# Pairs 6 to 21 of the second up-projection as a 2x2 block product over token halves with seven products

**Trace summary.** The page is one execution under the profiler, slowest core; times in us unless marked ns, Lnnn a source line. Parts: engine busy times, 40 slices in busy tenths (PEclk is TensorE's granted clock), DMA queues, the critical chain, the costliest instruction groups (busy, mean ns, idle before and its releaser), DMA issues.

```text
span 1706.4 us, 25548 instructions
## 1 busy us (share of the span) xinstructions
PE 1660.4 (97%) x9482; PEld 1431.2 (84%) x9482; DVE 1055.1 (62%) x1673; ACT 833.6 (49%) x1388; POOL 599.8 (35%) x320
## 2 busy tenths in 40 slices
PE   7999999998999999999999999999999999999997
PEld 2777888897889999999888889986668988888886
DVE  4779977667888888888657765245774622222114
ACT  3573444776465566555334453214884533334332
POOL 0223123453234444444333423332005334444444
PEclk9999999999999999999999999999999999999998
DMA  8423223443211223333733324364214213332231
GB/s 325 144 99 105 94 100 112 130 130 136 75 61 64 87 89 100 103 102 102 284 124 124 123 96 140 124 209 155 87 57 148 88 62 99 99 99 98 87 99 62
DMA packets 71226, 197.27 MB, mean 116 GB/s; under 512 B 6322, under 2 KB 27186, under 8 KB 69826
## 3 DMA queue, kind: packets, MB, share of 16 engines
q1 hardware_dynamic: 49268, 177.29, 30.5%
q10 hardware_dynamic: 21840, 18.40, 3.8%
HBM read 187.22 MB, written 8.45 MB: 115 GB/s over the span
## 4 chain that ended last, share of the span: by engine, by line
PE 80%; DVE 12%; ACT 3%; DMA 2%; issue 1%; POOL 1%; SPq 0%; DVEq 0%; ACTq 0%; POOLq 0%
PE ps L3402 19%; PE ps L2939 18%; PE ps L3559 6%; PE ps L3491 6%; PE ps L3047 5%; PE ps L2952 3%; PE ps L2938 3%; PE ps L3488 3%; PE ps L3352 2%; PE ps L3656 2%; PE ps L3635 2%; PE ps L3669 2%; PE ps L3053 1%; DVE raw L1822 1%; DMA raw<-in_weights 1%
## 5 line engine op out<-in xcount | busy, mean ns | idle before, releaser
L834 POOL TENSOR_TENSOR wsp<-raw,wsp 128x1024 fp32r<-128x1024 f32 x139 | 357.0, 2568 | 809.4 <-ACT wsp L947 808.9
L947 ACT ACTIVATE wsp<-raw 128x1024 fp32r<-128x1024 f32 x139 | 147.4, 1061 | 244.6 <-PE ps L2939 142.1
L2939 PE MATMUL ps<-uf,wsp 128*128 128x512 f32 x888 | 201.4, 389 | 0.0
L2939 PEld LDWEIGHTS ps<-uf,wsp 128*128 128x128 f32 x888 | 166.7, 188 | 34.6
L3491 PE MATMUL ps<-hsp,wsp 128*128 128x512 f32 x456 | 156.2, 395 | 0.5 <-DVE hsp L2662 0.5
L3402 PE MATMUL ps<-T,wun 128*128 128x384 f32 (+1 forms) x792 | 148.6, 340 | 4.1 <-DVE ps L1978 3.0
L2939 PE MATMUL ps<-u,wsp 128*128 128x512 f32 (+1 forms) x456 | 150.6, 367 | 0.0
L3402 PEld LDWEIGHTS ps<-T,wun 128*128 128x128 f32 x792 | 141.5, 190 | 4.8 <-issue 4.7
L2952 PE MATMUL ps<-wsp,u 128*128 128x512 f32 x576 | 132.8, 391 | 3.7 <-POOL wsp L834 2.7
L2952 PEld LDWEIGHTS ps<-wsp,u 128*128 128x128 f32 x576 | 107.7, 188 | 28.6 <-POOL wsp L834 3.4
L2938 PE MATMUL ps<-u,wsp 128*128 128x256 f32 (+1 forms) x408 | 125.1, 307 | 1.9 <-POOL wsp L834 1.9
(11 more groups left out here) (380 smaller groups left out, 3321.1 us busy)
## 6 DMA issues: line engine op xcount, KB each, us to landing
raw<-in_weights SPq DMA_DIRECT2D x281, 512.0 KB, 3.5
nab<-in_nabias ACTq DMA_DIRECT2D x32, 256.0 KB, 2.6
start_w<-in_start SPq DMA_DIRECT2D x6, 1024.0 KB, 20.0
hidden_scratch<-hid0a SPq DMA_DIRECT2D x16, 384.0 KB, 4.7
hid0a<-hidden_scratch SPq DMA_DIRECT2D x5, 768.0 KB, 6.8
h<-in_x SPq DMA_DIRECT2D x4, 768.0 KB, 9.5
mD<-rows_scratch ACTq DMA_DIRECT2D x12, 256.0 KB, 4.2
mqs<-rows_scratch ACTq DMA_DIRECT2D x12, 256.0 KB, 5.3
```

The source lines that it names most:

```text
L834: pool.tensor_tensor(w[:, 1, :], raw[:, raw_index(s) % 4, :], w[:, 0, :].bitcast(F32), ALU.subtract)\
L947: act.activation(split_of(s)[:, 0, :], raw[:, raw_s % 4, :], ACT.Copy).then_inc(*own.one(hi_ready))
L2939: mm = pe.matmul(lat, w, x_lat[:, k, xp, :], start=first, stop=last)
```

**Timings so far.**

- median of 3 runs: 1708.26 us (1707.71 to 1708.27)
- the profiled execution: its time, its span: 1708.19 us, 1706.4 us
- TensorE (PE) busy: 1660.4 us, 97%
- VectorE (DVE) busy: 1055.1 us, 62%
- ScalarE (ACT) busy: 833.6 us, 49%
- GpSimd (POOL) busy: 599.8 us, 35%
- mean granted clock of TensorE: 0.992 of full speed
- layer 1: out-projection in halves and up blocks 0 to 3: 1303.7 to 1354.2 us
- layer 1: up blocks 4 to 43: 1354.2 to 1572.0 us
- layer 1: down-projection: 1572.5 to 1693.1 us

**Reference program.**

```python
D_FF = 2816          # 22 tiles of 128 channels
def conv_ffn(u, w_up, conv_w, conv_b, w_down):
    a, g = jnp.split(u @ w_up, 2, axis=-1)          # gate and value, 2816 channels each
    # three taps along the tokens, one channel at a time
    a = lax.conv_general_dilated(a, conv_w[:, None, :], (1,), [(1, 1)],
                                 dimension_numbers=('NWC', 'WIO', 'NWC'), feature_group_count=D_FF) + conv_b
    return (jax.nn.gelu(a) * g) @ w_down
```

**Patch.** The first six pairs stay as they were. From pair 6 on, the tokens are cut into two halves of 256 and the 1024 input rows into two halves of 512, and gate and value of a pair are the two rows of a 2x2 block product. Seven products of half the tokens and half the rows (12 matmuls of 256 columns each, three passes for four slices) replace the eight that the plain form amounts to. The weight operands are A11, A12 (the two halves of the gate block), A22 (of the value block) and the sums S1 to S4; the token operands are the halves of uf and four forms T1 to T4, made once by VectorE and ScalarE during pairs 0 to 5. For each later pair VectorE makes S1, S2 and S4 into PSUM and their low parts, GpSimd makes the sum S3 and the low parts of S3, A11, A12 and A22, and ScalarE makes all seven high parts. ScalarE evicts three partial results (P1, P5, U2), and VectorE adds these to others in PSUM (C12, C11, C22). The gate is read once C11 and C12 stand, the value after C22 and the last product, P4, which TensorE issues within the next pair. ScalarE takes the evictions of P1 and P5 ahead of the gelu of the pair before; VectorE does the taps of the pair before between its C22 and the S1 sum of the next pair. For the last pair P4 falls between the first tiles of the down-projection. The weights of later pairs are loaded in the same 512 KB blocks. The core of the diff, in the order GpSimd, ScalarE, VectorE, TensorE:

```diff
-S_DOWN1 = S_UP1 + N_UP
+PLAIN = 6
+S_DOWN1 = S_UP1 + 2 * PLAIN
...
-    return order + [("w", s) for s in range(S_OUT1, S_END)]
+    order += [("w", s) for s in range(S_OUT1, S_DOWN1)] + [("v", n) for n in range(2 * PLAIN, N_UP)]
+    return order + [("w", s) for s in range(S_DOWN1, S_END)]
...
+        forms = {x: at(f"later_{x}", [P, KH, 2, H1], ar + 32768 + 8192 * (1, 2, 0, 3)[n], F32R)
+                 for n, x in enumerate(("T1", "T2", "T3", "T4"))}
...
+            later_low("A12", PLAIN)
+            later_s3_sum(PLAIN)
+            later_low("A11", PLAIN)
+            for j in range(PLAIN, FT):
+                if j + 1 < FT:
+                    later_low("A11", j + 1)
+                else:
+                    low(S_DOWN1, 0)
+                later_s3_low(j)
+                later_low("A22", j)
+                if j + 1 < FT:
+                    later_s3_sum(j + 1)
+                    later_low("A12", j + 1)
...
+                def gate_taken(j, src):
+
+                    par = j % 2
+                    if j == 0:
+                        act.wait_ge(*q.pad_zero.at(1))
+                    if j >= 2:
+                        act.wait_ge(q.conv_done.sem, j - 1)
+                        act.wait_ge(q.gel_ready.sem, j - 1)
+                    act.wait_ge(*own.last())
+                    dst = apad[:, par, L0C + 1:L0C + 1 + N_LAT]
+                    act.activation(in_halves(dst) if j >= PLAIN else dst, src, ACT.Copy).then_inc(*own.one(q.a_taken))
+                    act.wait_ge(*own.last())
+                    c = at_(vec, cv + 4 * j, 0)
+                    act.activation(conv1[:, par, :], apad[:, par, lo + 1:lo + 1 + w], ACT.Identity,
+                                   bias=c(3), scale=c(1)).then_inc(*own.one(q.c_ready))
...
+                def later_pair(j):
+
+                    Ba, Bc, Bb = up_banks(j)
+                    later_evicted(1, j, sP1b, Ba, "C11")
+                    if j + 1 < FT:
+                        later_raw("A11", j + 1)
+                    later_evicted(5, j, sP5b, Bb, "C22")
+                    if j + 1 < FT:
+                        later_sum("S1", j + 1)
                     else:
-                        act.wait_ge(q.conv_done.sem, j + 1 + 2 * i)
-                        if j >= 2:
-                            act.wait_ge(q.hid_made.sem, j - 1 + 2 * i)
-                        act.activation(gel[:, par, lo:lo + w], conv[:, par, lo:lo + w], ACT.Gelu_apprx_tanh)\
-                           .then_inc(*own.one(q.gel_ready))
-                        act.wait_ge(block_used.sem, s_count(s_up + n, i))
-                        next_high()
+                        high(s_down)
+                    if j > PLAIN:
+                        gate_activated(j - 1)
+                    later_sum("S3", j)
+                    later_raw("A22", j)
+                    later_evicted(6, j, sU2b, Ba, "C12")
+                    if j + 1 < FT:
+                        later_sum("S2", j + 1)
+                        later_sum("S4", j + 1)
+                        later_raw("A12", j + 1)
+                    else:
+                        hidden_high(0, 0)
+                    act.wait_ge(*combined1.at("C11", j))
+                    gate_taken(j, ps[:, Bc:Bc + 2, 0:H1])
...
+                    act.wait_ge(block_used.sem, s_up + 1)
+                    high(s_up + 4)
+                    gate(0)
+                    form_high("T1", S_OUT1 + 7)
+                    gate_activated(0)
+                    act.wait_ge(block_used.sem, s_up + 3)
+                    high(s_up + 5)
+                    gate(1)
+                    form_high("T2", S_OUT1 + 8)
+                    high(s_up + 6)
+                    gate(2)
+                    gate_activated(1)
+                    high(s_up + 7)
+                    gate_activated(2)
+                    high(s_up + 8)
+                    gate(3)
+                    form_high("T3", s_up + 4)
+                    high(s_up + 9)
+                    gate_activated(3)
+                    high(s_up + 10)
+                    gate(4)
+                    form_high("T4", s_up + 1)
+                    high(s_up + 11)
+                    gate_activated(4)
+                    later_raw("A12", PLAIN)
+                    later_sum("S2", PLAIN)
+                    gate(5)
+                    later_raw("A11", PLAIN)
+                    later_sum("S1", PLAIN)
+                    later_sum("S4", PLAIN)
+                    gate_activated(5)
+                    for j in range(PLAIN, FT):
+                        later_pair(j)
+                    act.wait_ge(*done1.at(2, FT - 1))
                     hidden_high(1, 1)
-                    up(N_UP - 1, 0)
+                    gate_activated(FT - 1)
+                    act.wait_ge(*done1.at(4, FT - 1))
+                    high(s_down + 1)
...
+                def gate_taps(j):
+
+                    par, c = j % 2, at_(vec, cv + 4 * j, 0)
+                    dve.wait_ge(q.c_ready.sem, j + 1)
                     dve.wait_ge(*own.last())
-                    dve.scalar_tensor_tensor(out=conv[:, par, lo:lo + w], in0=apad[:, par, lo:lo + w], scalar=c(0),
-                                             in1=conv[:, par, lo:lo + w], op0=ALU.mult, op1=ALU.add)\
+                    dve.scalar_tensor_tensor(out=conv1[:, par, :], in0=apad[:, par, lo:lo + w], scalar=c(0),
+                                             in1=conv1[:, par, :], op0=ALU.mult, op1=ALU.add)\
                        .then_inc(*own.one(dve_own))
                     dve.wait_ge(*own.last())
-                    dve.scalar_tensor_tensor(out=conv[:, par, lo:lo + w], in0=apad[:, par, lo + 2:lo + 2 + w],
-                                             scalar=c(2), in1=conv[:, par, lo:lo + w], op0=ALU.mult, op1=ALU.add)\
+                    dve.scalar_tensor_tensor(out=conv1[:, par, :], in0=apad[:, par, lo + 2:lo + 2 + w],
+                                             scalar=c(2), in1=conv1[:, par, :], op0=ALU.mult, op1=ALU.add)\
                        .then_inc(*own.one(q.conv_done))
...
+                def later_s1(j):
+
+                    left_half = later_raw(2 * j + 1, 0)
+                    dve.tensor_tensor(ps[:, 6, :], left_half, later_raw(2 * j + 1, 1), ALU.add).then_inc(*own.one(cum_ready))
...
+                def later_c22(j):
+
+                    Ba, Bc, Bb = up_banks(j)
+                    dve.wait_ge(*done1.at(7, j))
+                    dve.wait_ge(*evicted1.at("P5", j))
+                    dve.wait_ge(q.a_taken.sem, j + 1)
+                    dve.wait_ge(*own.last())
+                    dve.tensor_tensor(ps[:, Bc, 0:H1], ps[:, Ba, 0:H1], sP5b[:, :], ALU.add).then_inc(*own.one(gsc_ready))
+
+                def later_hidden(j):
+
+                    Ba, Bc, Bb = up_banks(j)
+                    dve.wait_ge(*done1.at(4, j))
+                    dve.wait_ge(q.gel_ready.sem, j + 1)
+                    dve.wait_ge(*own.last())
+                    dve.scalar_tensor_tensor(out=in_halves(hid_at(layer, j, 0, LAT, 2)), in0=ps[:, Ba:Ba + 2, 0:H1],
+                                             scalar=-1.0, in1=in_halves(gel1[:, j % 2, :]), op0=ALU.mult, op1=ALU.mult)\
+                       .then_inc(*own.one(q.g_taken))
...
+                def later_pair(j):
+
+                    if j > PLAIN:
+                        later_c22(j - 1)
+                        gate_taps(j - 1)
+                    if j + 1 < FT:
+                        later_s1(j + 1)
+                        later_s2(j + 1)
+                        later_low("S1", j + 1)
+                        later_s4(j + 1)
+                    if j > PLAIN:
+                        later_hidden(j - 1)
+                    if j + 1 < FT:
+                        later_low("S2", j + 1)
+                    else:
                         hidden_low(0, 0)
-                        hidden_low(1, 1)
-                    dve.wait_ge(q.gel_ready.sem, j + 1 + 2 * i)
-                    dve.wait_ge(block_used.sem, s_up + 2 * j + 2 + 4 * i)
-                    dve.tensor_tensor(hid_at(layer, j, i, LAT, 2), gel[:, par, L0C:L0C + N_LAT], ps[:, up1_bank(2 * j + 1), :], ALU.mult)\
-                       .then_inc(*own.one(q.g_taken))
+                    later_c12(j)
+                    later_c11(j)
+                    if j + 1 < FT:
+                        later_low("S4", j + 1)
...
+                    form_made("T1")
+                    gate_taps(0)
+                    form_low("T1")
+                    hidden_made(0)
+                    form_made("T2")
+                    gate_taps(1)
+                    hidden_made(1)
+                    gate_taps(2)
+                    form_low("T2")
+                    hidden_made(2)
+                    form_made("T3")
+                    gate_taps(3)
+                    hidden_made(3)
+                    form_low("T3")
+                    form_made("T4")
+                    gate_taps(4)
+                    hidden_made(4)
```

(207 more changed lines are left out.)

95 lines of the change are left out of this document (53 added, 42 removed).

**Outcome.** Slower: a run takes 0.51% more time than it did.

The changed kernel takes 1716.95 us in the median of five runs (1714.46 to 1719.59); the kernel before took 1708.26 us beside it. The ratio is 1.0051, with a 95% interval of 1.0039 to 1.0062: slower by half a per cent, as forecast.

What follows compares the result with a forecast made beforehand. The prediction took the ScalarE and VectorE loop, 11.3 us a pair, to bound the changed stretch instead of TensorE. Adding 6.7 us for 16 pairs and perhaps 1 us for forms and hand-overs, it stated 1715 us, range 1697 to 1724.

Steps and rivals of the forecast that it cites:

- What bounds the stretch, and what the matmuls save: Second up-projection, 1370 to 1572 us: TensorE bounds; a pair's matmuls shrink from 10.9 to 10.05 us, 12.8 us less over 16 pairs.
- The round trip through ScalarE and VectorE: Later pairs, C11 to next C11: small tasks on both engines take 10.8 to 11.9 us a pair, 11.3 taken.
- The collision of the S1 sum: VectorE's S1 sum in each pair: 1.77 us beside GpSimd's A11 low, as in layer 0, or 0.70 us if free.
- The first tap: First of VectorE's two taps in each pair's loop, after ScalarE scales the gate: 0.76 us.
- the time between the instructions: Gaps along the loop from C11 to C11: about 0.1 us between instructions.
- The waits of TensorE: In the pairs, TensorE's gain from narrower matmuls turns into waits for S3 low and S4 low.
- The forms and the hand-overs: Making T1 to T4 and the hand-over into and out of the block product add perhaps 1 us.
- The 16 pairs: Second up-projection: at 11.3 us each, 16 pairs cost 181 us, 6.7 us more than before.
- The other side: Rival: the loop overlaps better, pairs run at 10.1 to 10.4 us, kernel 1697 to 1701 us; faster by over 0.2%: 0.31.

**Why the prediction was right.**

**What bounds the stretch, and what the matmuls save.** The prediction put the 48 matmuls of 512 columns a pair at 10.9 us, and the 84 of 256 columns that replace them at 0.12 us each, 10.05 us. These prices held: in a kernel with both of the changes of order told below, two pairs in a row took 10.05 us each before the round trip held TensorE back again. The difference was summed wrongly, though: over 16 pairs these figures give 13.3 us and not 12.8, so the matmuls alone would have brought the kernel to about 1695.0 us and not 1695.5.

**The round trip through ScalarE and VectorE.** This is the main cause of the slower kernel, and the prediction named it: a pair cannot follow the one before sooner than the chain of small tasks passes from VectorE to ScalarE and back, from C11 (VectorE's last addition to the gate) of one pair to C11 of the next. The prediction put this turn at 10.8 to 11.9 us, 11.3 taken. The trace has 11.43 us for it, against TensorE's 10.05, and the stretch of blocks 4 to 43 took 226.7 us where it had taken 218.3. It is shown from both sides. With GpSimd's A11 low held back, so that the S1 sum takes 0.70 us and not 1.58, the pair took 10.58 us and the kernel 1706.7 us. With three instructions of ScalarE (gelu, S3 high, A22 high) moved into its 2.5 us wait, all work the same, it was 10.49 us and 1701.9 us. With both changes of order it was 10.23 us and 1698.7 us, against 1717.0 us for the change as made and 1708.3 us for the kernel before. Two more copies added in that wait left the pair at 11.43 us; the same two copies between A22 high and S2 high made it 12.11 us in most turns and the kernel 1726.1 us.

**The collision of the S1 sum, and the size of the turn.** The prediction left the S1 sum open between 0.70 and 1.77 us and took about the middle for the turn. The collision comes in nearly every pair, but GpSimd's A11 low starts 0.54 us ahead of the sum, so the sum loses 0.88 us, where it lost 1.07 us in layer 0 of the kernel before. That is 0.34 us more than the middle. The first tap was put at 0.76 us, the time of the second, and took 0.91 (in the last pair of the kernel before it had taken 1.52). Against these two the time between the instructions was put too high: 1.4 us in the sum, 1.06 us in the turn of the trace. So that 11.3 lies so near to 11.43 is in part luck.

**The waits of TensorE.** They were forecast for S3 low and S4 low. Only S3 low was right: 16.5 us in 15 waits on the matmuls between 1410 and 1570 us, and none for S4 low, so this step failed in part. S3 low lies on a branch of the round trip. It is where the delay shows, not where it is made: holding GpSimd's A11 low back made the kernel 10 us faster.

**The forms and the hand-overs, and the total.** The making of the token operands T1 to T4 and the way into and out of the new pairs were put at 1 us; blocks 4 to 11, during which the forms are made, took 0.9 us more than their matmuls need and the last part of the kernel 0.6 us more. No run took the forms apart, so which instruction costs this is open. The 16 pairs took 182.2 us where they had taken 174.7, 7.5 us more, against 6.7 forecast. The forecast's own terms, 1708.3 + 6.7 + 1, add up to 1716.0 us, 1 us above the 1715 that it states.

**The other side.** The rival was that the loop overlaps better, the pairs run at 10.1 to 10.4 us and the kernel takes 1697 to 1701 us. With both changes of order the kernel lands there (10.23 us, 1698.7 us), so the path was real, but as ordered the loop does not reach it. The time of 1716.95 us lies 2 us from the 1715 forecast. VectorE at 76% and ScalarE at 66% would by busy shares alone have left room for 10.1 us a pair, and the forecast would have been 1697 us.

**What to carry to other kernels.**

Where a change makes the bound engine's work smaller and hands small tasks to in-order engines, add up the round trip from one iteration to the next along the order of their instructions; busy shares of 76, 66 and 59% can stand beside a period that none of them fills. The name of the releaser shows only the last link: follow it back until the chain meets itself, check in the program that each link is a wait that it contains (with both changes of order, the name TensorE ahead of S2 high was a coincidence), and look in it for an engine that waits long in one place and has movable work right behind that wait. Two instructions that are slower when they meet, here VectorE's sum of two SBUF inputs and GpSimd's A11 low, may be worth a deliberate wait if one of them has slack. "Perfetto Trace Analysis" of the Trainium skill, section "Optimization Strategy", tells the reader to find the gaps on the engine and what semaphore ends them; in the trace of the changed kernel the first answer is GpSimd, with 16.5 us of waits, and only the third step back (ScalarE's 35.9 us for the S2 sum) is a place where an edit helped.

**What the hardware showed.**

- fp32r matmuls of 256 columns keep 0.12 us each over long stretches with a new weight load for each one: in the kernel with both changes of order, 823 in 100 us, weight loads busy for 98.8 of these, at the full granted clock. At 512 columns it is 0.227 us in the kernel before. So half the columns take 0.53 of the time, and a product scheme that has 7/8 of the columns keeps 10.1/10.9 = 0.93 of the time.
- A VectorE sum with both inputs in SBUF took 0.70 us alone, 1.58 us when GpSimd had started 0.54 us before it, and 1.77 us in layer 0 of the kernel before, where GpSimd had started 0.08 us before it. Where the sum began first, by 0.17 us, it kept its 0.70 us and GpSimd's instruction took 1.69 us in place of 1.29. The first tap took 0.9 to 0.95 us where it began in the last 0.4 us of GpSimd's A12 low and 0.75 us where it did not. In the changed kernel the delay of the sum stood in the chain, and 0.85 of its 0.88 us came back when it was taken away.
